# Expert weights of a mixture-of-experts layer: transfers of 2 MB into four slots in place of 1 MB into eight

**Profile.** One profiled execution on the slowest core, in us unless ns is written; L12 is line 12 of the kernel. 1 busy time (PEld: TensorE's weight loads), 2 busy tenths in 40 slices (PEclk: granted clock), 3 DMA queues, 4 the chain that ended last, 5 costly groups with the idle time before them and its releaser, 6 DMA issues.

```text
span 1813.9 us, 20833 instructions
## 1 busy us (share of the span) xinstructions
PE 1621.8 (89%) x7154; PEld 1137.5 (63%) x7154; DVE 1194.0 (66%) x1173; ACT 740.2 (41%) x676; POOL 260.5 (14%) x328
## 2 busy tenths in 40 slices
PE   2999999999999659999999999999999999999670
PEld 2788888887778446665565565666556566655450
DVE  5788888888778786564565555557555555655355
ACT  3322222223462344463454455356354534634331
POOL 0000000000002230211231221122122112111000
PEclk8899999999999869999999999999999999999795
DMA  7233333333457838999999999999999999999715
GB/s 290 84 93 107 101 93 93 93 93 116 140 174 268 293 105 349 412 405 421 406 406 405 419 404 406 423 406 403 411 411 404 400 421 401 403 409 393 316 48 232
DMA packets 170733, 528.50 MB, mean 291 GB/s; under 512 B 13709, under 2 KB 105869, under 8 KB 117963
## 3 DMA queue, kind: packets, MB, share of 16 engines
q1 hardware_dynamic: 158636, 494.52, 70.0%
q0 software_dynamic: 12064, 33.57, 5.1%
HBM read 520.17 MB, written 17.30 MB: 296 GB/s over the span
## 4 chain that ended last, share of the span: by engine, by line
PE 66%; DMA 13%; DVE 9%; issue 8%; ACT 3%; SPq 0%; POOL 0%; POOLq 0%; ACTq 0%; DVEq 0%
PE ps L1653 29%; PE ps L1664 9%; PE ps L1502 8%; PE ps L1503 8%; PE ps L1504 8%; DMA craw<-in_w_down_dram 7%; ACT csplit L666 2%; DMA craw<-in_w_gu_dram 2%; DMA ada_ring<-in_ada_w_dram 1%; DVE ae L1190 1%; DVE csplit L1089 1%; PE ps L1679 1%; DVE acc L831 1%; DMA prow<-in_cf_conv_dram 1%; PE ps L1689 1%
## 5 line engine op out<-in xcount | busy, mean ns | idle before, releaser
L1089 DVE TENSOR_TENSOR csplit<-craw,csplit 128x2048 fp32r<-128x2048 f32 x204 | 464.2, 2291 | 318.2 <-ACT csplit L666 318.1
L666 ACT ACTIVATE csplit<-craw 128x2048 fp32r<-128x2048 f32 x204 | 389.8, 1913 | 323.8 <-DMA craw<-in_w_down_dram 148.6
L1653 PE MATMUL ps<-csplit,xe 128*128 128x512 f32 x1632 | 377.0, 392 | 0.8 <-DVE csplit L1089 0.8
L1653 PEld LDWEIGHTS ps<-csplit,xe 128*128 128x128 f32 x1632 | 309.2, 190 | 66.7 <-DVE csplit L1089 1.5
L1653 PE MATMUL ps<-csplit,ae 128*128 128x512 f32 x816 | 217.3, 423 | 41.0 <-DVE ae L1190 41.0
L1502 PE MATMUL ps<-hT,split 128*128 128x512 f32 x576 | 227.4, 395 | 2.5 <-DVE hT L846 2.5
L1664 PE MATMUL ps<-craw,xs 128*64 128x512 f32 x1024 | 226.8, 595 | 0.0
L1503 PE MATMUL ps<-hT,split 128*128 128x512 f32 x576 | 225.2, 391 | 0.0
L1504 PE MATMUL ps<-hT,split 128*128 128x512 f32 x576 | 225.1, 391 | 0.0
L1653 PEld LDWEIGHTS ps<-csplit,ae 128*128 128x128 f32 x816 | 163.4, 205 | 82.8 <-issue 47.8
L866 DVE SCALAR_TENSOR_TENSOR cv<-v,pcol,cv 128x512 f32<-128x512 f32 x240 | 180.3, 751 | 7.3
(11 more groups left out here) (295 smaller groups left out, 1626.7 us busy)
## 6 DMA issues: line engine op xcount, KB each, us to landing
craw<-in_w_gu_dram SPq DMA_DIRECT2D x264, 1024.0 KB, 14.2
craw<-in_w_down_dram SPq DMA_DIRECT2D x132, 1024.0 KB, 10.5
raw<-in_w_in_dram SPq DMA_DIRECT2D x72, 512.0 KB, 4.0
ada_ring<-in_ada_w_dram POOLq DMA_DIRECT2D x32, 512.0 KB, 5.6
ada<-in_ada_w_dram SPq DMA_DIRECT2D x8, 1024.0 KB, 23.1
yt<-y_rows SPq DMA_DIRECT2D x8, 1024.0 KB, 11.9
raw<-in_sc_out_dram SPq DMA_DIRECT2D x8, 512.0 KB, 4.8
raw<-in_cf_out_dram SPq DMA_DIRECT2D x8, 512.0 KB, 3.7
```

Of the source, the lines that this page charges most:

```text
L666: act.activation(csplit[q][:, 0, :], craw[slot][:, :], ACT.Copy).then_inc(c_hi, 1)
L1089: dve.tensor_tensor(csplit[q][:, 1, :], craw[slot][:, :], csplit[q][:, 0, :].bitcast(F32), ALU.subtract).then_inc(c_lo, 1)
L1653: last = pe.matmul(ps[:, b, :], stand[:, a, k, :], csplit[q][:, w, col:col + HALF], start=False, stop=(end and a == 1))
```

**Old kernel.**

| what | value |
|---|---|
| time, median of 3 | 1818.42 us (1816.43 to 1819.78) |
| profiled execution | 1815.69 us, of which the span is 1813.9 us |
| PE busy over the span | 1621.8 us (89%) |
| DMA over the span | mean 291 GB/s; 494.52 MB by the hardware queue |
| stretch of the experts, 780 to 1740 us | PE busy 902.89 of 960 us, DMA share 0.98, 398 GB/s |
| `craw` from `w_gu` | 264 transfers of 1024 KB, median 14.2 us from issue to landing |
| `craw` from `w_down` | 132 transfers of 1024 KB, median 10.5 us from issue to landing |
| line 1653, operand `ae` (big down) | PE idle before it 41.0 us in all, until VectorE's line 1190 |

**Task.**

```python
def run_block(args):                      # one block of rows, one expert e
    xblk, e = args
    hg = xblk @ w_gu[e] + b_gu[e]         # (n, 1024) @ (1024, 2048)
    gt = jnp.minimum(hg[:, :D_FF], SWIGLU_LIMIT)
    up = jnp.clip(hg[:, D_FF:], -SWIGLU_LIMIT, SWIGLU_LIMIT)
    act = (up + 1.0) * gt * jax.nn.sigmoid(gt * SWIGLU_ALPHA)
    return act @ w_down[e] + b_down[e]    # (n, 1024) @ (1024, 1024)
...
x = x + gate2 * rms_norm(y, moe_post_g[l])   # y: the four experts of each of 512 tokens, weighted
```

**Modification.** Two consecutive units are loaded by one transfer of 2 MB, 16 KB per partition, into one of four slots of 2 MB; the memory is the same. Each issue waits until both units of its slot have been used, and both units count as landed when the transfer has. Which row of the weights lies on which partition changes with it, so the transposes of tokens and activations read every second or fourth column instead of a run or every second one.

```diff
-        craw = [at(f"craw{u}", unit_at[u], [P, 2 * D]) for u in range(RAW)]
+        craw2 = [at(f"craw2_{u}", off, [P, 2, 2 * D]) for u, off in enumerate((o_ht, o_ht + 16 * KB, o_cv, o_s))]
+        craw = [craw2[u // 2][:, u % 2, :] for u in range(RAW)]
...
-        unit_full = [sem(f"unit_full{u}") for u in range(RAW)]
+        unit_full = [sem(f"unit_full{u}") for u in range(RAW // 2)]
...
-                    return w_gu[0, ds(e, 1), i * P:(i + 1) * P, :].rearrange("e p n -> p (e n)")
-                return w_down[0, ds(e, 1), (i - KC) * 2 * P:(i - KC + 1) * 2 * P, :].rearrange("e (p i) n -> p (e i n)", i=2)
+                    return w_gu[0, ds(e, 1), i * P:(i + 2) * P, :].rearrange("e (p i) n -> p (e i n)", i=2)
+                return w_down[0, ds(e, 1), (i - KC) * 2 * P:(i - KC + 2) * 2 * P, :].rearrange("e (p i) n -> p (e i n)", i=4)
...
-                sp.dma_start(craw[slot][:, :], src).then_inc(unit_full[slot], 16)
+                sp.dma_start(double(slot), src).then_inc(unit_full[slot // 2], 16)
...
                 e_s = expert_at(j * 2 + 1)
-                for i in range(KC):
-                    sp.wait_ge(c_lo, j * UNITS + (i + 1))
-                    next_unit(i, e_s, i)
+                for i in range(0, KC, 2):
+                    sp.wait_ge(c_lo, j * UNITS + (i + 2))
+                    next_double(i, e_s, i)
                 e_b = expert_at(j * 2)
-                for i in range(4):
-                    sp.wait_ge(s_mm, j * UNITS + (i + 1))
-                    next_unit(i, e_b, KC + i)
-                for i in range(4):
-                    sp.wait_ge(s_mm, j * UNITS + (4 + i + 1))
-                    next_unit(4 + i, e_s, KC + i)
+                for i in range(0, 4, 2):
+                    sp.wait_ge(s_mm, j * UNITS + (i + 2))
+                    next_double(i, e_b, KC + i)
+                for i in range(0, 4, 2):
+                    sp.wait_ge(s_mm, j * UNITS + (4 + i + 2))
+                    next_double(4 + i, e_s, KC + i)
                 if nxt is not None:
                     e_n = expert_at(nxt * 2)
-                    for i in range(4):
-                        sp.wait_ge(c_lo, j * UNITS + (KC + i + 1))
-                        next_unit(i, e_n, i)
-                    for i in range(4):
-                        sp.wait_ge(s_mm, j * UNITS + (KC + i + 1))
-                        next_unit(4 + i, e_n, 4 + i)
+                    for i in range(0, 4, 2):
+                        sp.wait_ge(c_lo, j * UNITS + (KC + i + 2))
+                        next_double(i, e_n, i)
+                    for i in range(0, 4, 2):
+                        sp.wait_ge(s_mm, j * UNITS + (KC + i + 2))
+                        next_double(4 + i, e_n, 4 + i)
...
-                act.wait_ge(unit_full[slot], landed)
+                act.wait_ge(unit_full[slot // 2], landed)
...
+            def two_of(k):
+
+                first = k // 2 * 2 * P + k % 2
+                return slice(first, first + 2 * P - 1, 2)
...
-                    last = pe.transpose(ps[:, 2 + k // 4, k % 4 * P:(k % 4 + 1) * P], xg[:, k * P:(k + 1) * P], ident[:, :])
+                    last = pe.transpose(ps[:, 2 + k // 4, k % 4 * P:(k % 4 + 1) * P], xg[:, two_of(k)], ident[:, :])
```

More of the change, by code:

```diff
@@ L156, in build @@
         ua = at("ua", o_rows + 8 * KB, [P, D])
-        unit_at = [o_ht + u * 8 * KB for u in range(4)] + [o_cv, o_cv + 8 * KB, o_s, o_s + 8 * KB]
-        craw = [at(f"craw{u}", unit_at[u], [P, 2 * D]) for u in range(RAW)]
+        craw2 = [at(f"craw2_{u}", off, [P, 2, 2 * D]) for u, off in enumerate((o_ht, o_ht + 16 * KB, o_cv, o_s))]
+        craw = [craw2[u // 2][:, u % 2, :] for u in range(RAW)]
         csplit4 = at("csplit4", o_s + 16 * KB, [P, SPL, 2, 2 * D], F32R)
@@ L333, in load, with double_src, double, first_double @@
                 sp.dma_start(dst, src).then_inc(raw_full[s], 16)
-            def unit_src(e, i):
+            def double_src(e, i):
                 if i < KC:
-                    return w_gu[0, ds(e, 1), i * P:(i + 1) * P, :].rearrange("e p n -> p (e n)")
-                return w_down[0, ds(e, 1), (i - KC) * 2 * P:(i - KC + 1) * 2 * P, :].rearrange("e (p i) n -> p (e i n)", i=2)
[L341 to L346, removed]
+                    return w_gu[0, ds(e, 1), i * P:(i + 2) * P, :].rearrange("e (p i) n -> p (e i n)", i=2)
+                return w_down[0, ds(e, 1), (i - KC) * 2 * P:(i - KC + 2) * 2 * P, :].rearrange("e (p i) n -> p (e i n)", i=4)
+            def double(slot):
+                return craw2[slot // 2][:, :, :].rearrange("p u n -> p (u n)")
+            def first_double(i):
+                sp.dma_start(double(i), double_src(0, i)).then_inc(unit_full[i // 2], 16)
+            def next_double(slot, e, i):
+                src = double_src(e, i)
                 if not isinstance(src.offset, int):
                     sp.lower_val(src.offset * 4)
-                sp.dma_start(craw[slot][:, :], src).then_inc(unit_full[slot], 16)
+                sp.dma_start(double(slot), src).then_inc(unit_full[slot // 2], 16)
             def expert_at(i):
@@ L376, in over_loads @@
-            def over_loads(k, e):
[L378 to L387, removed]
+                    for i in range(0, 4, 2):
+                        sp.wait_ge(c_lo, j * UNITS + (KC + i + 2))
+                        next_double(i, e_n, i)
@@ new lines, in pair_loads @@
+                    for i in range(0, 4, 2):
+                        sp.wait_ge(s_mm, j * UNITS + (KC + i + 2))
+                        next_double(4 + i, e_n, 4 + i)
+            def over_loads(k, e):
+                for i in range(0, 4, 2):
+                    sp.wait_ge(c_lo, k * UNITS + (N_UNITS - 4 + i + 2))
+                    sp.wait_ge(s_mm, N_UNITS - 4 + i + 2)
+                    next_double(4 + i, e, i)
+                for i in range(0, 4, 2):
+                    sp.wait_ge(c_lo, k * UNITS + (N_UNITS - 4 + i + 2))
+                    next_double(i, e, 4 + i)
+                for i in range(0, 4, 2):
+                    sp.wait_ge(c_lo, k * UNITS + (N_UNITS + i + 2))
+                    next_double(4 + i, e, KC + i)
@@ L427, in _ @@
                 sp.dma_start(gbc[:, r, :], src[0:1, :].broadcast_to((P, D))).then_inc(gbc_full, 16)
-            for i in range(4):
-                first_unit(i)
+            for i in range(0, 4, 2):
+                first_double(i)
             for g in range(4):
@@ L436, in _ @@
             sp.wait_ge(ada_used, 4 * KC + RING)
-            for i in range(4, 6):
-                first_unit(i)
+            first_double(4)
             for t in range(TT):
@@ L442, in _ @@
             sp.wait_ge(mod2_done, 2)
-            for i in range(6, 8):
-                first_unit(i)
+            first_double(6)
             sp.wait_ge(route_step, 3)
@@ L662, in c_high @@
             def c_high(n, slot, landed, q):
-                act.wait_ge(unit_full[slot], landed)
+                act.wait_ge(unit_full[slot // 2], landed)
                 act.wait_ge(c_mm, n + 1)
-                act.activation(csplit[q][:, 0, :], craw[slot][:, :], ACT.Copy).then_inc(c_hi, 1)
+                act.activation(csplit[q][:, 0, :], craw[slot], ACT.Copy).then_inc(c_hi, 1)
             def big_high(j, i):
@@ L1088, in c_low @@
                 dve.wait_ge(c_hi, n + 1)
-                dve.tensor_tensor(csplit[q][:, 1, :], craw[slot][:, :], csplit[q][:, 0, :].bitcast(F32), ALU.subtract).then_inc(c_lo, 1)
+                dve.tensor_tensor(csplit[q][:, 1, :], craw[slot], csplit[q][:, 0, :].bitcast(F32), ALU.subtract).then_inc(c_lo, 1)
             def big_low(j, i):
@@ L1657, in small_unit @@
             def small_unit(slot, landed, stands, banks, end):
-                pe.wait_ge(unit_full[slot], landed)
+                pe.wait_ge(unit_full[slot // 2], landed)
                 col = 0
@@ L1694, in turn_small, with four_of @@
                 for i in range(4):
-                    last = pe.transpose(ps[:, 5, i * P:(i + 1) * P], xgs[:, i * P:(i + 1) * P], ident[:, :])
+                    last = pe.transpose(ps[:, 5, i * P:(i + 1) * P], xgs[:, two_of(i)], ident[:, :])
                 last.then_inc(xs_tr, 1)
-            def rows_of(d, r):
-                return slice(d * 2 * P + r, (d + 1) * 2 * P + r - 1, 2)
+            def four_of(d, q):
+                return slice(d * 4 * P + q, (d + 1) * 4 * P + q - 3, 4)
             def turn_acts(blk, q):
                 pe.wait_ge(act_done, q + 1)
[L1704 to L1707, removed]
+                for k in range(KC):
+                    last = pe.transpose(ps[:, k // 4, k % 4 * P:(k % 4 + 1) * P], ua[:, four_of(k // 4, k % 4)], ident[:, :])
                 last.then_inc(ae_tr, 1)
@@ L1711, in turn_small_acts @@
                 pe.wait_ge(act_done, j * 2 + 2)
[L1712 to L1715, removed]
+                for i in range(4):
+                    last = pe.transpose(ps[:, 5, i * P:(i + 1) * P], ua[:, four_of(0, i)], ident[:, :])
                 last.then_inc(as_tr, 1)
```

**Estimate beforehand.** The prediction took the weight stream to bound the 16 expert pairs, TensorE close behind; 1 us a pair net, 16 us, plus about 1 us at start and end gave 1835 us, range 1804 to 1868.

**Outcome.** Slower: a run takes 3.5% more time than it did.

The changed kernel takes 1881.84 us (median of 4, 1878.9 to 1882.96) against 1818.59 us (median of 4): ratio 1.0347, 95% interval 1.0329 to 1.0365. It is 63 us slower. Its profiled execution took 1878.9 us, of which the span is 1877.2 us.

What follows compares the result with a forecast made beforehand.

Steps and rivals of the forecast that it cites:

- The weight stream sets the pace, with TensorE only some 3 us behind.: Expert pairs: DMA engines busy throughout a pair of 63.9 us at 409 GB/s, TensorE for 60.66 us of it.
- 0 to 1% more rate from the long runs.: Weight stream: 16 KB runs add 0 to 1% rate, at most 0.6 us a pair, engines being full at 8 KB.
- At small down the queue is nearly empty, and the late refill opens a gap of 1 to 3 us.: Small down: each issue waits about 2 us for its slot's second unit, stopping the stream for 1 to 3 us.
- `ae` comes up to 1.9 us later.: Ahead of big down: the first split can't overlap the second unit's landing, so TensorE waits up to 1.9 us longer.
- These partly hide in one another; I take 1 us a pair net of the rate.: Per expert pair: stream gap and later `ae` partly overlap; less the rate gain, 1 us a pair, 16 us in all.
- the net term: Per expert pair: the loss left after partial hiding and the rate gain, taken as 1 us.
- the forecast's own upper terms: Per pair, largest sizes: small down gap 3 us, `ae` later by 1.9 us, rate gain 0.6 us.
- The strided transposes cost nothing.: Transposes of tokens and activations with strided columns: no cost that the forecast could see.
- The way to the other side: Pairs: stream 2% or more faster, queue enough at small down, 1 us less a pair, 1802 us; faster by over 0.2%: 0.22.

**Why the prediction was wrong.**

The main cause of the 63 us: the weight stream had almost no slack at small down, and the change took from it in two ways, by refilling a slot only when both its units are used, and by handing both over only when both have landed. With 1 MB transfers kept, the late refill alone cost 29 us, the whole landing alone 45 us, both together 67 us, while the layout alone cost none (1818.9 us). With four places of a pair put back to 1 MB (the first two and the last two big down units, the next expert's first two gate/up units and its second four) and seven transfers left at 2 MB, the changed kernel ran at 1816.12 us, the time of the kernel before.

Point by point:

- "The weight stream sets the pace, with TensorE only some 3 us behind." Right for the kernel before: a DMA share of 1.00 over a pair of 63.90 us. After the change neither is busy throughout: in a pair of 68.21 us the DMA share is 0.93 and TensorE is busy 61.76 us. Each waits for the other in turn.
- "0 to 1% more rate from the long runs." It was 1 to 2%: 429 GB/s where 420 stood in big gate/up, and 427 in the 10 us from 1040 us, with small gate/up on TensorE, where the kernel before had 422 in the 10 us from 1030 us. No gain of it shows in the median. The Trainium skill, "DMA: Bandwidth & Descriptors", section "Measured (HBM→SBUF, 128 partitions, SWDGE, issued from GpSimd)", gives 341 GB/s for a single transfer of 1 MB and 425 for one of 16 MB. This trace differs for transfers of 1 MB that SyncE issues and that stand in a queue: back to back they ran at 420 GB/s already, so a larger one had little to win.
- "At small down the queue is nearly empty, and the late refill opens a gap of 1 to 3 us." Right place, too small: 4.7 us of 8 are without transfers (share 0.41). With the late refill alone it was 1.4 us of 8, as forecast; with the whole landing alone, where nothing is refilled late by rule, it was 2.4 us, as big down and with it small down come later.
- "`ae` comes up to 1.9 us later." Right in kind: 2.2 us (7.80 us in place of 5.60 from landing to big down).
- "These partly hide in one another; I take 1 us a pair net of the rate." This is the step that failed: the net term was 1 us and measured 3.93. Nearly nothing hid: the forecast's own upper terms, 3 us of gap and 1.9 us of `ae` less 0.6 us of rate, add up to 4.3. The two do not run side by side. They stand one behind the other in a loop that closes over the pair: refill at small down, 14 units of stream, landing of the down units, split, big down, small down, refill. In the changed trace its parts are 41.7 us of stream (DMA share 0.98), 7.8 us from landing to big down and 18.5 us of TensorE (busy for 18.46), 68.0 in all. The runs with one half of the change each show the same: 29 and 45 us, and 67 together.
- What the prediction did not price: joined units cost at three places on the splitting side, not only at the first down units. In program order, the next expert's first split stands ahead of the copy that small down needs, and the last down units' rests stand ahead of the small gate. In the changed kernel TensorE's waits from 780 to 1650 us are all for `ae` (80.5 us); the other two show once that one is shorter. With only the first down units put back, the kernel took 1878.29 us, as the late refill and those others set the pace; with all three and the refill put back it took 1816.12 us. That a place costs by its landing and not by its later issue is argued from the order of work, not shown by a run. The sizes of the steps in between (4, 22, 9 and 32 us) depend on the order in which the places were put back and are no shares of the cost.
- "The strided transposes cost nothing." Right in the time: 1.0008 (0.9996 to 1.0019). In the trace they rise a little, from 0.87 to 0.95 us for eight.
- The way to the other side, 1802 us by 2% more rate, did not come about. The rate rose by 1 to 2%, but the queue was not full enough to use it: the DMA share of a pair fell from 1.00 to 0.93.

**What to carry to other kernels.**

A ring of half as many slots of twice the size holds the same bytes but keeps less of them in flight: each slot is refilled one use later and handed over one landing later. Before joining transfers, find the place of the loop where the queue is shortest (the smallest time from issue to landing, the dip in the DMA share), and join only those whose consumers don't stand ahead of something that frees the next slot; here seven of the twelve transfers of a pair could stay joined. The DMA engines (share 1.00) and TensorE (60.66 of 63.90 us) were both near full in this loop, and two delays on the path from one to the other and back nearly added up (29 and 45 us alone, 67 together). In such a case look for the closed chain and sum it, before saying that one hides the other.

**What the runs showed of the hardware.**

- A queue that has run empty does not come back at once. After the issue at 1076.93 us the windows of 2 us show 66, 213 and then 451 GB/s, so some 3 us pass before the full rate. From 1074.5 to 1077.5 us nothing moves at all; the first half microsecond after that has 262 GB/s.
- A wait of TensorE can cost more than its own length, as its clock is lower behind it. In the changed kernel TensorE had idled 6.45 us until 1058.46 us; the window from 1060 us has the granted clock at 0.50, the lower of the two levels, 1.2 GHz:

```profile
1060.00:1062.00 2.00, 2.00 (x6) 1.56 (x5) 2.00 (x2) 0.00 (x0) 0.00 (x0) 0.50 1.02 434
1062.00:1064.00 2.00, 2.00 (x10) 1.61 (x9) 1.97 (x4) 0.63 (x1) 0.00 (x0) 0.95 0.96 410
```

  The first 24 products of big down took 7.49 us there. In the kernel before most pairs, with 2.3 to 3.4 us of idle time, took 7.1 to 7.4 us for them too, but two (idle 2.44 and 2.50 us) took 5.74 and 5.71 us. Nearly the same wait can leave either clock behind it; the kernel before, two neighbouring pairs and the first 2 us of big down in each:

```profile
1102.75 5.74 PE L1653 MATMUL ps<-csplit,ae 128*128 128x512 f32 x24 [2.44 <-DVE ae L1190]
1166.70 7.26 PE L1653 MATMUL ps<-csplit,ae 128*128 128x512 f32 x24 [2.46 <-DVE ae L1190]
```

```profile
1102.75:1104.75 2.00, 2.00 (x9) 1.66 (x10) 2.00 (x2) 1.40 (x1) 0.00 (x0) 1.00 1.05 438
1166.70:1168.70 2.00, 2.00 (x5) 1.61 (x6) 2.00 (x2) 1.38 (x1) 0.00 (x0) 0.50 1.01 422
```

  Over the run big down's products are busy 232.3 us in the changed kernel, 217.3 before and 208.4 with the four places put back. So some 15 us of the 63 are longer products and not idle time; no run shows this part alone.
- A gather that stands behind joined transfers lands later. After the last pair TensorE waits for the gather `xg`: 11.0 to 11.4 us in the kernel before and in the four runs whose transfers are all of 1 MB, 14.0 to 14.2 us in the five kernels with transfers of 2 MB. That is 3 us of the 63; what delays the gather is not shown.
- In the run with the four places put back 12 pairs took 63.64 us each (782.59 to 1546.26 us) in place of 64.26, and yet the medians are equal. The gain goes again at the ends, some 3 us at each of three places: these pairs begin at 782.59 us in place of 779.62, the last pair takes 66.46 us (1609.58 to 1676.04 us) in place of 63.49 (1614.51 to 1678.00 us), and the wait for the gather behind it is 14.12 us in place of 11.00.
